# Attention scores in the middle of a V tile instead of between two tiles

**Trace summary.** One profiled execution on the slowest core, in us unless ns is written; L12 is line 12 of the kernel. 1 busy time (PEld: TensorE's weight loads), 2 busy tenths in 40 slices (PEclk: granted clock), 3 DMA queues, 4 the chain that ended last, 5 costly groups with the idle time before them and its releaser, 6 DMA issues.

```text
span 757.4 us, 16986 instructions
## 1 busy us (share of the span) xinstructions
PE 747.5 (99%) x6448; PEld 736.3 (97%) x6448; DVE 536.9 (71%) x1000; ACT 458.3 (61%) x611; POOL 228.5 (30%) x186
## 2 busy tenths in 40 slices
PE   8999999999999999999999999999999999999996
PEld 8999999999999999999999999999999999999996
DVE  6976877888888465466746846756788888888452
ACT  7754658566665556368548647746867566665452
POOL 2352256222233323302322322320214222233320
PEclk9999999999999999999999999999999999999998
DMA  9764365656554756844664384384545656554731
GB/s 284 224 199 150 112 224 167 210 181 218 169 180 143 236 184 200 259 130 148 197 207 145 122 260 130 111 257 146 169 163 172 210 179 216 172 175 147 232 113 55
DMA packets 140301, 136.24 MB, mean 180 GB/s; under 512 B 3825, under 2 KB 139201, under 8 KB 140260
## 3 DMA queue, kind: packets, MB, share of 16 engines
q1 hardware_dynamic: 129620, 130.43, 53.2%
q10 hardware_dynamic: 10640, 5.25, 2.8%
HBM read 134.54 MB, written 1.13 MB: 179 GB/s over the span
## 4 chain that ended last, share of the span: by engine, by line
PE 92%; DVE 3%; ACT 2%; issue 1%; DMA 1%; POOLq 0%; POOL 0%; DVEq 0%
PE bank L1417 15%; PE bank L1419 15%; PE bank L1418 15%; PE banks L1417 9%; PE banks L1419 9%; PE banks L1418 9%; PE bank L1664 3%; PE bank L1666 3%; PE bank L1665 3%; PE banks L1698 2%; PE banks L1709 2%; PE bank L1451 1%; PE bank L1453 1%; PE bank L1452 1%; PE bank L1501 1%
## 5 line engine op out<-in xcount | busy, mean ns | idle before, releaser
L483 POOL TENSOR_TENSOR wlo<-raw,whi 128x512 fp32r<-128x512 f32 x162 | 215.1, 1360 | 479.2 <-ACT whi L530 479.2
L530 ACT ACTIVATE whi<-raw 128x2048 fp32r<-128x2048 f32 (+2 forms) x135 | 236.4, 1751 | 179.4 <-PE bank L1419 91.5
L906 DVE TENSOR_TENSOR wlo<-raw,whi 128x1024 fp32r<-128x1024 f32 x162 | 198.1, 1260 | 7.2 <-ACT whi L530 6.6
L1417 PE MATMUL bank<-xsA,whi 128*128 128x256 f32 x528 | 147.3, 279 | 0.0
L1419 PE MATMUL bank<-xsA,wlo 128*128 128x256 f32 x528 | 146.0, 277 | 0.0
L1418 PE MATMUL bank<-xsA,whi 128*128 128x256 f32 x528 | 146.0, 276 | 0.0
L1417 PE MATMUL bank<-xsB,whi 128*128 128x256 f32 x480 | 134.4, 280 | 0.3 <-DVE wlo L906 0.3
L1419 PE MATMUL bank<-xsB,wlo 128*128 128x256 f32 x480 | 132.8, 277 | 0.0
L1418 PE MATMUL bank<-xsB,whi 128*128 128x256 f32 x480 | 132.8, 277 | 0.0
L1417 PEld LDWEIGHTS bank<-xsA,whi 128*128 128x128 f32 x528 | 99.2, 188 | 0.6 <-DVE cb L1198 0.5
L1418 PEld LDWEIGHTS bank<-xsA,whi 128*128 128x128 f32 x528 | 99.2, 188 | 0.1
(11 more groups left out here) (213 smaller groups left out, 1564.5 us busy)
## 6 DMA issues: line engine op xcount, KB each, us to landing
raw<-in_f_w_up SPq DMA_DIRECT2D x44, 1024.0 KB, 5.1
raw<-in_w_kv SPq DMA_DIRECT2D x24, 1024.0 KB, 5.7
raw<-in_f_w_down SPq DMA_DIRECT2D x16, 1024.0 KB, 5.2
raw<-in_b_w_q SPq DMA_DIRECT2D x12, 1024.0 KB, 5.3
raw<-in_a_w_in SPq DMA_DIRECT2D x10, 1024.0 KB, 5.9
raw<-in_f_w_down SPq DMA_DIRECT2D x8, 768.0 KB, 4.8
Bi<-bias_by_distance ACTq DMA_DIRECT2D x16, 320.0 KB, 4.7
raw<-in_a_w_out SPq DMA_DIRECT2D x4, 1024.0 KB, 5.7
```

Of the source, the lines that this page charges most:

```text
L483: o = g.tensor_tensor(wlo[s][:, ka:kb, :], raw[s][:, ka * CW:kb * CW] .rearrange("p (k c) -> p k c", c=CW), whi[s][:, ka:kb, :].bitcast(F3 ...
L530: o = a.activation(whi[s][:, k0:k1, :], raw[s][:, k0 * CW:k1 * CW] .rearrange("p (k c) -> p k c", c=CW), ACT.Copy)
L906: v.tensor_tensor(wlo[s][:, ka:kb, :], raw[s][:, ka * CW:kb * CW].rearrange("p (k c) -> p k c", c=CW), whi[s][:, ka:kb, :].bitcast(F32), A ...
L1417: t_.matmul(ps, hi_w, hi_x, start=first, stop=False)
```

**Starting point.**

| what | value |
|---|---|
| time, median of 3 | 759.9 us |
| the profiled execution's own time | 759.15 us |
| its span | 757.4 us |
| TensorE busy (PE) | 747.5 us, 99% |
| VectorE busy (DVE) | 536.9 us, 71% |
| ScalarE busy (ACT) | 458.3 us, 61% |
| share of TensorE in the chain that ended last | 92% |
| granted TensorE clock, mean | 0.996 |

**Task.**

```python
q = (rmsnorm(x, norm_g) @ w_q).reshape(Bsz, S, N_GROUPS, B_HEADS, B_HEAD_DIM)
kv = (rmsnorm(x, kv_norm_g) @ w_kv).reshape(Bsz, S, 2, N_GROUPS, B_HEADS, B_HEAD_DIM)
...
s = jnp.einsum('bnqrhe,bnkrhe->bnrhqk', qb, kc).astype(jnp.float32) * (dh ** -0.5) + bias
s = jnp.where(valid, s, -jnp.inf)
m = jnp.max(s, axis=-1, keepdims=True)
p = jnp.exp(s - m)
l = jnp.sum(p, axis=-1)
o = jnp.einsum('bnrhqk,bnkrhe->bnrhqe', p.astype(vc.dtype), vc).astype(jnp.float32) / l[..., None]
...
w = jax.nn.softmax(jnp.stack(lses), axis=0)
out = jnp.sum(w[..., None] * jnp.stack(outs), axis=0)[:, :S]
```

**Change tried.** The scores 1, 2 and 3 of a block are issued by TensorE inside V tiles 1, 3 and 5, directly behind the transposes 0, 2 and 4, where they stood behind those tiles. Scores 0 stay in the middle of V tile 0. The lists of the other engines are unchanged.

```diff
                 for j in range(4):
                     tile(j, 0)
                     tile(j, 1)
+                def between(m):
+
+                    if m:
+                        turned(m - 1)
+                    if m % 2 or m == 0:
+                        scores((m + 1) // 2)
+
                 for m in range(6):
-                    tile(4 + m // 2, m % 2, lambda: turned(m - 1) if m else scores(0))
-                    if m % 2:
-                        scores(m // 2 + 1)
+                    tile(4 + m // 2, m % 2, lambda: between(m))
                 if last:
                     turned(5)
                     projected(0, 2)
```

**Estimate beforehand.** TensorE, busy 99% of the span, was taken to bound the kernel, so its waits count. Waits of 7.2 and 1.5 us less 1.8 us saved give +6.9 us on 759.9: 766.8 us, range 762.3 to 770.0.

**Effect.** Slower: a run takes 1.1% more time than it did.

The changed kernel takes 767.27 us (median of 5 runs, 767.06 to 768.36) against 759.59 us for the kernel before in the same comparison. The ratio is 1.0106, with a 95% interval of 1.0096 to 1.0117: 7.7 us slower.

A forecast was written before the change was run, and what follows sets the result against it.

The forecast's parts named there:

- Earlier scores are of no use to VectorE: Odd V tiles: VectorE keeps its order, low part of V before the scores' bias, so scores issued earlier gain it nothing.
- The chain comes 1.1 us later and gets back at most 0.31 us: Transposes after odd V tiles: late bias, exponential and scaling make TensorE wait about 0.9 us, 8 times, 7.2 us.
- 0.5 us at the third group in three blocks: Third moved scores, three blocks where another tile follows: no V copy in the chain, so shorter TensorE waits, 1.5 us total.
- The last block's projection hides it: Third moved scores of the last block: the projection covers the delay, so no loss was counted there.
- The saved changes of kind give back 1.8 us: TensorE at each moved group: one change between kinds of matmul fewer, about 0.15 us saved, 12 times, 1.8 us.
- The strongest way to the other side: ScalarE's chain closes up behind the scores, TensorE never waits, only the saving remains: 758.2 us; chance of faster 0.07.

**Why the prediction was right: the chain it followed was the one that broke, and errors of size nearly cancelled.**

**The main cause.** The change makes the kernel 7.7 us slower (767.27 us against 759.59 us) because TensorE now waits for ScalarE's scaling before the transposes: 12 waits of matmuls, none of which was there in the list of TensorE's waits before. They come about through VectorE. With the scores inside an odd V tile that tile ends about 1.3 us later, VectorE copies the tile before it applies the bias to scores that have long been ready, and ScalarE's exponential and next scaling follow from that bias. With VectorE's bias put ahead of its V copy and nothing else altered, the changed kernel took 760.06 us and 11 of the 12 waits were gone: nearly all of the loss is that order.

**"Earlier scores are of no use to VectorE": right.** In the changed kernel the scores start at 397.76 us and their bias at 401.48 us, with 1.84 us of idle time before the V copy that stands between. The two engines' lists fit each other before the change: scores came out just as the V copy was done.

**"The chain comes 1.1 us later and gets back at most 0.31 us; about 0.9 us at transposes 2 and 4, eight times, 7.2 us": the right place, somewhat too much.** The distances between transposes grew by 0.61 and 0.69 us in a looped block and by 0.84 and 0.73 us in the last, 5.5 us in all. The prediction's own figures, 1.1 us less the 0.31 us of an idle gap and the 0.12 us of slack between scaling and transposes, give 0.67 us; it counted the gap only in part and the slack as nothing. That 0.67 us lies so near is luck, because both figures were too small. In the second block the V tile ended 1.27 us later. And from V's low part to the scaling the chain takes 404.90 - 401.07 = 3.83 us after the change, and 402.29 - 397.87 = 4.42 us before, so it won 0.59 us. Another 0.07 us of slack went, and 0.61 us were left. The bias follows the V copy after 0.41 us instead of 0.57 us, since it has no scores to wait for, and the copy of transposes follows the exponential's start after 0.73 us instead of 1.13 us, since the transposes are ready earlier against the chain.

**"0.5 us at the third group in three blocks, since no V copy lies in the chain there": right.** It was 0.43 us, 1.3 us in all. Before the change the scaling there ended at 418.23 us and the transposes started at 418.64 us, 0.41 us of slack where the other two groups had 0.11 and 0.12 us.

**"The last block's projection hides it": wrong, and worth 1.3 us.** This looked only at the half head whose scores were moved, and there it held (from transposes 5 to 6 of the last block it takes 2.83 us, and 2.84 us before). The scores also stood in front of the transposes that directly follow the last V tile, with no half tile in between, and covered the time in which ScalarE made the high part of that tile and then the scaling. Without them the step takes 4.52 us instead of 3.21 us. With that one group put back behind its tile the kernel took 766.11 us instead of 767.27 us, the 1.18 us wait vanished and the longest left was 0.6 us. The cover was double: with ScalarE's scaling put first (and the bias too) this wait went, but the projection behind it waited 0.81 us for VectorE's V copy, and the time stayed at 759.83 us.

**"The saved changes of kind give back 1.8 us": wrong, they give back nothing.** The first matmul after a change between kinds of matmul (products of a tile, transposes, scores) takes longer, 0.39 us behind the scores where 0.28 us is usual, and the prediction expected one such change fewer per group to save about 0.15 us. Over a stretch with equal work and no wait (transposes 0 to transposes 1) the changed kernel needs 4.59 us and the one before 4.61 us. The first matmul behind the scores is as long as before, 0.39 us, and the first weight load of the scores now starts 0.17 us late behind the transposes. The list of waits of TensorE's weight loads shows it in the kernel after:

```profile
PEld banks L1709 <- ACT SB L800: 8.9, 15, 1.4
PEld banks L1698 <- issue: 2.0, 12, 0.2
```

The second row is new. The first stood in the list of the kernel before too, as 1.1 us in 4 waits of at most 0.3 us.

Of the second row, twelve times 0.17 us is 2.0 us, about what was to be saved. With the scores ahead of the transposes in the same tile that row is gone, and the stretch from one even-numbered transposes group to the next is 0.06 to 0.13 us shorter in a looped block than before the change: there some of the saving was made. What in the engine makes one order cost more than the other was not tested.

**The sum.** Forecast: 7.2 + 1.5 - 1.8 = 6.9 us. By the starts of transposes: 5.5 + 1.3 + 1.3 = 8.1 us, with nothing given back. A saving that did not exist (1.8 us) and a missed wait (1.3 us) on one side, and too large terms for the others (1.7 and 0.2 us) on the other, left the forecast loss 1.2 us too small. The forecast time of 766.8 us was only 0.5 us too low, because it started from 759.9 us, where the kernel before took 759.59 us, and because the medians differ by only 7.7 us; the last section has a likely reason for that.

**The strongest way to the other side, "the chain closes up, no wait appears, 758.2 us" (759.9 - 1.8 is 758.1): did not happen.** The chain did close up more than the 0.31 us that were counted, by 0.59 us, but not by the 1.27 us that the tile came late.

**That the scores inside a tile cost TensorE time of their own: refuted.** With the scores and transposes exchanged inside the tile, the same work at the same place took 760.04 us. The moved scores then give the scaling 1.1 us more time and the waits at transposes 2 and 4 are gone.

The Trainium skill's page "Perfetto Trace Analysis" (section "Optimization Strategies") advises, when the matmul engine is idle waiting for others, to optimize the engines that block the critical path. The runs agree: the 7 us came back by reordering VectorE, which was only 70% busy, with TensorE's list left as changed.

**What to carry to other kernels.**

Short work between two tiles is not only work: it is cover for whatever hangs on the tile's end. Before it is moved ahead of that end, follow what the tile's consumers do next in their own fixed order, and count the slack until the result is wanted again; here it was about 0.1 us (scaling done at 403.01 us, transposes at 403.13 us), against about 1.3 us taken away. Or keep the work ahead of what it feeds: with the scores in front of the transposes inside the same tile, and no other engine's list touched, the kernel took 760.04 us. If a producer is moved earlier, its consumer's place in the other engine's list has to move with it, and every consumer behind the moved work has to be looked at, the special case of the last block as well.

**What the runs showed of the hardware that was not expected.**

The cost of a change between kinds of matmul depends on the order. Transposes followed by scores cost 0.17 us of TensorE's weight loads sitting idle with nothing shown as a reason; scores followed by transposes had no such row, and a pair of V tiles took 7.75 us instead of the 7.81 to 7.88 us of the kernel before, where scores and transposes stood apart.

The clock at the end of the kernel can differ between executions. In the profiled execution of the kernel after, the last eight matmuls took 2.08 us, where the kernel before took 1.16 us for the same. Its windows (start and end, length, busy time and count of TensorE, of its weight loads, of VectorE, ScalarE and GpSimd, granted clock, DMA share, GB/s) show why:

```profile
748.30:758.00 9.70, 8.86 (x79) 8.66 (x77) 1.17 (x3) 1.27 (x4) 0.00 (x0) 1.00 0.00 0
758.90:761.00 2.10, 2.08 (x8) 1.78 (x8) 0.83 (x3) 0.08 (x1) 0.00 (x0) 0.50 0.00 0
```

and the same eight in the kernel before:

```profile
750.60:751.90 1.30, 1.16 (x8) 0.96 (x8) 0.50 (x3) 0.18 (x2) 0.00 (x0) 0.99 0.00 0
```

In the one the granted clock was at its lower level of 1.2 GHz, in the other at 2.4 GHz. In both, TensorE had been busy (8.86 of 9.70 us in the first window) and waited 0.84 us and then 0.62 us for VectorE in the closing sums. The profiled execution took 768.36 us, the other four of the kernel after 767.06 to 767.58 us, and the difference of spans (9.2 us) is larger than that of the medians (7.7 us) partly for this reason.

The medians themselves mix such executions. Beside the experiments, 11 executions of the kernel before had a mean granted clock of 0.997 and took 758.58 to 759.16 us, and 8 had 0.995 and took 759.48 to 760.10 us. Of the kernel after, the three at 0.997 took 767.06 to 767.27 us and the one at 0.995 took 768.36 us. At equal clock the two kernels lie about 8.5 us apart (758.75 and 767.24 us, the medians at 0.997), nearer to the 8.15 us of the traces than to 7.7 us. These are two comparisons at two times, and only the profiled executions show where the clock fell, so this is a likely reason and not a shown one.

The Trainium skill's page "TensorE: Matmul & The Clock Gate" (section "Part 1: The HAM clock gate") lists two states of the clock gate that one sees, 1.2 GHz and 2.4 GHz; the windows with 0.50 and 1.00 agree.
